# A state-space scan made from pairwise decays, transposed, in one transformer block's kernel

### What is the reference?

```python
def ssd_chunked(x, dt, a, bm, cm):          # chunks of 128; the 16 meta rows are the first chunk's only real rows
    a_cs = jnp.cumsum(adt, axis=-1)
    lmat = segsum_exp(a_cs)                 # exp(a_cs[l] - a_cs[s]) for s <= l, else 0
    cb = jnp.einsum('bclgn,bcsgn->bgcls', cc, bc)
    y_diag = jnp.einsum('bgcls,bgecls,bcsgep->bclgep', cb, lmat, xdt)
    decay_states = jnp.exp(a_cs[..., -1:] - a_cs)
    states = jnp.einsum('bcsgn,bgecs,bcsgep->bcgepn', bc, decay_states, xdt)
    chunk_decay = jnp.exp(a_cs[..., -1])
    def step(carry, inp):
        st, dec = inp
        return carry * dec[..., None, None] + st, carry
    _, prev = lax.scan(step, init, ...)
    y_off = jnp.einsum('bclgn,cbgepn,bgecl->bclgep', cc, prev, jnp.exp(a_cs))
    return (y_diag + y_off).reshape(b, length, h, p).astype(x.dtype)

def ssd_branch(z, xs, bm, cm, dt_raw, ...):
    ...                                     # convolution over time and silu give xs, bm, cm; dt = softplus
    y = ssd_chunked(...)[:, pad:]
    y = y + xh * d_skip[:, None]
    y = y.reshape(b, t, SSM_INNER) * jax.nn.silu(z)
    yg = rms_norm(y by groups of 512 channels, ssm_norm_g)
```

### Which lines change?

The states are gone. Each group now makes y transposed (channels on partitions, 256 tokens along the free axis) from three sources that act on all their targets through decays: the first token tile on 256 tokens, the second on 128, the meta rows on 256. z is projected transposed too (weights as the stationary operand), the gate, the sum and the norm work on channel rows, the sum of squares over channels is a matmul with ones, and nothing is turned back. The decays' arguments come from three `tensor_tensor` minima in place of single heads' `tensor_scalar`, and the subtraction moves into the bias of ACT's exp. The sums' load moves ahead of block Z2 and gets four small copies for the meta rows; x·D is folded into DVE's read of y.

```diff
             for n, name in enumerate(BLOCKS):
-                if name == "QI":
+                if name == "Z2":
                     sp.wait_ge(sums_out, 16)
                     load_sums(0)
                     load_sums(1)
...
-            def z_proj(g, t):
-                if g or t:
-                    pe.wait_ge(z_used, 2 * g + t)
+            def z_tile(g, j):
                 for k in range(KD):
-                    mm = pe.matmul(bank(7), hnT[:, k, real(t)], wslot(f"Z{g}")[:, k, :], start=(k == 0), stop=(k == KD - 1))
-                mm.then_inc(z_ps, 1)
+                    mm = pe.matmul(bank(6 + j // 2)[:, SEQ * (j % 2):SEQ * (j % 2) + SEQ], wslot(f"Z{g}")[:, k, P * j:P * j + P],
+                                   hnT[:, k, N_META:T_ALL], start=(k == 0), stop=(k == KD - 1))
+                if j % 2:
+                    mm.then_inc(z_ps, 1)
-            def y_diag(g, t):
...
+            def group_sums(g):
+                pe.wait_ge(ysq_sum, 2 * g + 2)
+                pe.wait_ge(xrow_ok, 3 * min(g + 2, GROUPS))
+                pe.matmul(bank(4)[:, 0:SEQ], ones, y_square[:, 0:SEQ], start=True, stop=True).then_inc(gsum_ps, 1)
+            def y_group(g):
...
+                for j in range(4):
+                    heads_of = [(o, 2 * j + o, slice(HD * (2 * j + o), HD * (2 * j + o) + HD)) for o in range(2)]
+                    out_ = [bank(j % 2)[64 * o:64 * o + 64, SEQ * (j // 2):SEQ * (j // 2) + SEQ] for o in range(2)]
...
+                    for o, h, hc in heads_of:
+                        pe.matmul(out_[o], xdt[:, 0, hc], decay0[:, h, :], start=True, stop=False)
...
+                    for o, h, hc in heads_of:
+                        pe.matmul(out_[o][:, P:SEQ], xdt[:, 1, hc], decay1[:, h, :], start=False, stop=False)
...
+                    for o, h, hc in heads_of:
+                        q, i = h % 4, h // 4
+                        mm = pe.matmul(out_[o], xdt_meta[32 * q:32 * q + N_META, HD * i:HD * i + HD],
+                                       decay_meta[32 * q:32 * q + N_META, i, :], start=False, stop=True)
                 mm.then_inc(yd_ps, 1)
             for g in range(GROUPS):
+                loaded(pe, f"Z{g}")
+                pe.wait_ge(*((z_used, 2 * g - 1) if g else (conv_ok, 20)))
+                z_tile(g, 0)
+                z_tile(g, 1)
                 if g:
                     pe.wait_ge(xrow_ok, 3 * g)
+                    pe.wait_ge(cb_copied, g)
+                    pe.wait_ge(groot_ok, g - 1)
+                else:
+                    pe.wait_ge(conv_ok, CONV_TILES)
+                    pe.wait_ge(xbc_ok, 4)
                 for t in range(RT):
                     for j in range(4):
                         mm = turn(bank(4 + t)[:, P * j:P * j + P], xbcT[:, 4 * g + j, real(t)])
                     mm.then_inc(xrow_ps, 1)
+                for i in range(2):
+                    for q in range(4):
+                        mm = pe.matmul(bank(2)[32 * q:32 * q + 32, HD * i:HD * i + HD], xbcT[:, 4 * g + 2 * i + q // 2, 0:32],
+                                       ident[:, HD * (q % 2):HD * (q % 2) + HD], start=True, stop=True)
...
+                for q in range(4):
+                    mm = pe.matmul(bank(2)[32 * q:32 * q + 32, P:P + SEQ], xbcT[:, 16 + g, 0:32], xbcT[:, 20 + g, N_META:T_ALL],
+                                   start=True, stop=True)
+                mm.then_inc(xrow_ps, 1)
...
+                    mm = pe.matmul(bank(3)[:, SEQ * t:SEQ * t + SEQ - P * t], xbcT[:, 16 + g, real(t)], xbcT[:, 20 + g, N_META + P * t:T_ALL],
                                    start=True, stop=True)
+                mm.then_inc(cb_ps, 1)
                 if g:
-                    pe.wait_ge(xrow_ok, 3 * g + 3)
-                    y_turn(g - 1)
...
+                    pe.wait_ge(z_used, 2 * g)
+                z_tile(g, 2)
                 if g:
+                    group_sums(g - 1)
+                z_tile(g, 3)
+                y_group(g)
...
+            def decay_exp(g, rows, first, last):
+                d = (decay0, decay1)[rows]
+                for h in range(first, last):
+                    i = act_f(d[:, h, :], d[:, h, :], ACT.Exp, bias=neg_acs[:, rows, GH * g + h:GH * g + h + 1])
+                i.then_inc(exp_ok, 1)
+            def squared(g):
+                act_e.wait_ge(y_ok, g + 1)
...
+                act_f(y_square, yT.rearrange("p j t -> p (j t)"), ACT.Square).then_inc(ysq_ok, 1)
+            def rooted(g):
+                act_e.wait_ge(gsum_ps, g + 1)
...
+                act_f(rstd_y, bank(4)[:, 0:SEQ], ACT.Sqrt, scale=1.0 / 512, bias=stat[:, 8:9]).then_inc(groot_ok, 1)
             for g in range(GROUPS):
+                decays(g)
+                if g:
+                    squared(g - 1)
...
+            def decay_args(g, n):
+                hs = slice(GH * g, GH * g + GH)
+                rows, first, last, col = ((0, 0, 4, 0), (1, 0, GH, P), (0, 4, GH, 0))[n]
...
+                if g:
+                    dve.wait_ge(yd_ps, g)
+                d = (decay0, decay1)[rows][:, first:last, :]
+                V.tensor_tensor(d, sums_bc[g % 2].rearrange("p (h c) -> p h c", h=GH)[:, first:last, col:SEQ],
+                                acs[:, rows, hs][:, first:last].unsqueeze(2).broadcast_to([P, last - first, SEQ - col]),
+                                ALU.min).then_inc(arg_ok, 1)
             for j in range(CONV_TILES):
...
+                if j in (21, 22, 23):
+                    decay_args(0, j - 21)
+            def decay_products(g):
+                dve.wait_ge(cb_ps, g + 1)
+                V.tensor_tensor(split(cb[:, 0:4 * P], 2)[:, :, 0:P], split(bank(3), 2)[:, :, 0:P],
+                                tri_le.unsqueeze(1).broadcast_to([P, 2, P]), ALU.mult).then_inc(cb_masked, 1)
...
+                for n, (d, c, width) in enumerate(((decay0[:, 0:4, :], cb[:, 0:SEQ], SEQ), (decay1, cb[:, SEQ:SEQ + P], P),
+                                                   (decay_meta, cb[:, 3 * P:3 * P + SEQ], SEQ), (decay0[:, 4:GH, :], cb[:, 0:SEQ], SEQ))):
+                    dve.wait_ge(exp_ok, 4 * g + n + 1)
+                    V.tensor_tensor(d, d, c.unsqueeze(1).broadcast_to([P, d.shape[1], width]), ALU.mult).then_inc(decay_ok, 1)
...
             for g in range(GROUPS):
+                if g:
+                    for n in range(3):
+                        decay_args(g, n)
+                    y_sum(g - 1)
+                decay_products(g)
+                gate_z(g, 0)
                 if g:
                     y_store(g - 1)
+                gate_z(g, 1)
+            y_sum(GROUPS - 1)
             y_store(GROUPS - 1)
```

More of the change, by code:

```diff
@@ L139, in build @@
     g2_cols = cols2[:, 16:24]
+    skip_col = [cols2[:, 24 + j:25 + j] for j in range(16)]
     def carver(region, start=0):
@@ L166, in build @@
     xbcT = split(carve(CONV_TILES * T_ALL), CONV_TILES)
[L167 to L173, removed]
+    yT = split(carve(4 * SEQ), 4)
     xr = split(carve(2 * 512), 2)
     xdt = split(carve(2 * 512), 2)
[L176 to L181, removed]
-    sums_bc = [carve(GH * SEQ), hrow.rearrange("p t d -> p (t d)")]
-    acs_rows = carve(SEQ)
[L184 to L191, removed]
+    decay1 = split(carve(GH * P), GH)
+    cb = carve(3 * P + SEQ)
+    sums_bc = [carve(GH * SEQ), hrow.rearrange("p t d -> p (t d)")]
+    sums_meta = [split(carve(2 * SEQ), 2) for _ in range(2)]
+    conv_acc_flat = carve(3 * T_ALL)
+    conv_acc = split(conv_acc_flat, 3)
+    decay_meta = split(conv_acc_flat[:, 0:2 * SEQ], 2)
+    xm, xdt_meta = conv_acc_flat[:, 512:640], conv_acc_flat[:, 640:768]
+    bc = split(carve(2 * 32), 2)
+    dt_x, dt_n, dt_e, dt_l, dtv, adt = (split(carve(96), 3) for _ in range(6))
+    ea_log = carve(32)
+    acs = split(carve(4 * 32), 4)
+    neg_acs = split(carve(2 * 32), 2)
+    acs_rows = carve(SEQ)
+    rstd_y = acs_rows
+    to_end = carve(32)
+    dt_meta, to_end_meta = carve(8), carve(8)
+    decay0 = split(last_slot[:, 0:GH * SEQ], GH)
+    y_square = last_slot[:, 2048:3072]
+    gated = last_slot[:, 3072:4096]
     carve = carver(arena)
@@ L389, in _ @@
                     g = 2 + int(name[1])
-                    sp.wait_ge(arg_ok, 4 * g - 4)
+                    sp.wait_ge(arg_ok, 3 * g - 3)
+                    sp.wait_ge(exp_ok, 4 * g - 4)
                     load_sums(g)
@@ L499, in _, with add_squares @@
             pool.wait_ge(vec_in, 16)
-            pool.wait_ge(dt_dve, 5)
+            pool.wait_ge(dt_act, 3)
+            def add_squares(g):
+                pool.wait_ge(ysq_ok, g + 1)
+                pool.tensor_tensor(y_square[:, 0:512], y_square[:, 0:512], y_square[:, 512:1024], ALU.add).then_inc(ysq_sum, 1)
+                pool.wait_ge(ysq_sum, 2 * g + 1)
+                pool.tensor_tensor(y_square[:, 0:256], y_square[:, 0:256], y_square[:, 256:512], ALU.add).then_inc(ysq_sum, 1)
             for g in range(GROUPS):
-                hs = slice(GH * g, GH * g + GH)
+                if g:
```

(195 more changed lines are left out.)

112 lines of the change are left out of this document (29 added, 83 removed).

### Where does the old version spend its time?

The page is one execution under the profiler, slowest core; times in us unless marked ns, Lnnn a source line. Parts: engine busy times, 40 slices in busy tenths (PEclk is TensorE's granted clock), DMA queues, the critical chain, the costliest instruction groups (busy, mean ns, idle before and its releaser), DMA issues.

```text
span 1476.1 us, 14479 instructions
## 1 busy us (share of the span) xinstructions
PE 1405.0 (95%) x5968; PEld 594.3 (40%) x5968; DVE 374.7 (25%) x880; ACT 222.8 (15%) x457; POOL 48.0 (3%) x37
## 2 busy tenths in 40 slices
PE   7999899998999999999899999999999999999997
PEld 6885554444444453333233333333333333333332
DVE  4656772503320122121121111111211111111111
ACT  2114332123320021010010001000100100100101
POOL 1503110000000000000000000000000000000000
PEclk9999899999999999999999999999999999999999
DMA  8443213063228358999999999999999999999995
GB/s 356 173 178 136 86 57 143 1 283 115 69 103 323 154 192 359 426 430 434 431 430 433 431 432 432 429 432 430 431 432 426 434 429 428 430 433 429 428 430 215
DMA packets 24542, 473.94 MB, mean 321 GB/s; under 512 B 3920, under 2 KB 4080, under 8 KB 5520
## 3 DMA queue, kind: packets, MB, share of 16 engines
q1 hardware_dynamic: 24448, 473.24, 76.5%
q10 hardware_dynamic: 48, 0.03, 0.0%
HBM read 472.18 MB, written 1.08 MB: 321 GB/s over the span
## 4 chain that ended last, share of the span: by engine, by line
PE 63%; DMA 31%; DVE 3%; ACT 1%; issue 1%; POOL 0%; SPq 0%; DVEq 0%; ACTq 0%; POOLq 0%
DMA weights<-in_w_gate_up_dram 30%; PE ps L967 21%; PE ps L653 7%; PE ps L551 6%; PE ps L991 5%; PE ps L733 4%; PE ps L741 4%; PE ps L525 2%; PE ps L576 2%; PE ps L846 2%; PE ps L824 2%; PE ps L1001 1%; PE ps L927 1%; DVE arena L1388 1%; PE ps L585 1%
## 5 line engine op out<-in xcount | busy, mean ns | idle before, releaser
L967 PE MATMUL ps<-weights,hnT 128*64 128x512 f32 x2000 | 451.5, 606 | 32.5 <-DMA weights<-in_w_gate_up_dram 32.5
L967 PEld LDWEIGHTS ps<-weights,hnT 128*64 128x64 f32 x2000 | 145.0, 139 | 323.2 <-issue 264.5
L991 PE MATMUL ps<-weights,hnT 128*64 128x512 f32 x1016 | 225.1, 596 | 0.7 <-ACT hnT L1070 0.7
L1070 ACT ACTIVATE hnT<-ps 128x512 f32<-128x512 f32 (+1 forms) x95 | 49.9, 525 | 785.8 <-PE ps L525 562.7
L1663 DVE TENSOR_SCALAR ssmT<-ps 128x512 f32<-128x512 f32 x32 | 22.1, 692 | 475.0 <-PE ps L967 475.0
L991 PEld LDWEIGHTS ps<-weights,hnT 128*64 128x64 f32 x1016 | 70.1, 137 | 132.9 <-issue 126.7
L653 PE MATMUL ps<-weights,hnT 128*128 128x512 f32 x224 | 98.0, 594 | 1.6 <-issue 1.6
L551 PE MATMUL ps<-hnT,weights 128*128 128x272 f32 x352 | 81.4, 393 | 0.0
L551 PEld LDWEIGHTS ps<-hnT,weights 128*128 128x128 f32 x352 | 66.8, 190 | 13.9 <-issue 0.4
L1070 ACT ACTIVATE arena<-ps 128x512 f32<-128x512 f32 (+6 forms) x89 | 40.6, 489 | 165.2 <-PE ps L653 85.0
L1001 PE MATMUL ps<-hnT 64*128 64x512 f32 x256 | 63.6, 615 | 0.8 <-DVE hnT L1690 0.8
(11 more groups left out here) (214 smaller groups left out, 956.3 us busy)
## 6 DMA issues: line engine op xcount, KB each, us to landing
weights<-in_w_gate_up_dram SPq DMA_DIRECT2D x53, 4096.0 KB, 20.5
weights<-in_w_down_dram SPq DMA_DIRECT2D x28, 4096.0 KB, 17.7
weights<-in_w_blocks_dram SPq DMA_DIRECT2D x28, 2048.0 KB, 8.3
weights<-in_w_gate_up_dram SPq DMA_DIRECT2D x6, 3072.0 KB, 16.9
weights<-in_w_gate_up_dram SPq DMA_DIRECT2D x8, 2048.0 KB, 8.6
weights<-in_w_down_dram SPq DMA_DIRECT2D x4, 2048.0 KB, 13.7
arena<-in_w_gate_up_dram SPq DMA_DIRECT2D x5, 1024.0 KB, 12.4
weights<-in_w_gate_up_dram SPq DMA_DIRECT2D x4, 1024.0 KB, 7.4
```

The source lines that it names most:

```text
L967: mm = pe.matmul(bank(4 + b)[64 * a:64 * a + 64, :], xe[:, 2 * (k % 4) + k // 4, :], w[:, FF * b + 512 * a:FF * b + 512 * a + 512], start= ...
L991: mm = pe.matmul(bank(7)[64 * c:64 * c + 64, :], actT[:, P * j + SLOTS * a:P * j + SLOTS * a + SLOTS], pair[kk % 2][:, 512 * c:512 * c + 5 ...
L1070: return nc.scalar.activation(o, i, ACT.Copy)
```

### What were the times without the change?

| what | value |
|---|---|
| time, median of 3 runs | 1478.39 us (1474.43 to 1478.57) |
| profiled execution | 1478.17 us, span 1476.1 us |
| busy share of the span | PE 95%, DVE 25%, ACT 15%, POOL 3% |
| chain of waits | PE 63%, DMA 31%, DVE 3%, ACT 1% |
| HBM read | 472.18 MB, 321 GB/s over the span |

### What was predicted before the run?

PE was taken to set the scan's pace (busy 26.3 of 28.3 us in the second group). At about 24 us a group, four groups save about 17 us and the start 2 more: likeliest 1459 us, range 1450 to 1469.

### Did it help?

Faster: a run takes 1.8% less time than it did.

The changed kernel took 1449.58 us (median of four; 1448.05 to 1450.57) beside 1477.68 us for the kernel before: a ratio of 0.9816, 95% interval 0.9805 to 0.9828, 28.1 us less. The forecast was 1459 us, with a range that began at 1450, so the time lies just under its edge.

A forecast was written before the change was run, and what follows sets the result against it.

The forecast's parts named there:

- the scan's saving moves everything behind it: After the scan: what the scan saves should move everything after it, the experts' weight stream included; attention is PE-bound too.
- the new group: Each scan group: about 24 us with the transposes that stay, four groups saving about 17 us.
- the start: Start of the scan, where z now runs while decays are prepared: 2 us more saved.
- z: z projection in each scan group: keeps its columns, 14.4 us a group.
- the four pairs of y products: Added in each scan group: four pairs of heads over 256, 128 and 256 columns, pairs overlapping, about 4.5 us.
- the meta rows' turns and products with C: Added PE work in each scan group: about 2 us more.
- the sum of squares: Added PE work in each scan group: 0.5 us.
- the turns of x and C·B: Each scan group: the 24 us included transposes that stay, without a size of their own; the sum left room for 2.6.
- What the forecast listed as taken away: Each scan group: decay products 4.5 us, four state products 6, turning back y and B about 1.5, idle time 2.
- The low clock: PE in the scan: the low granted clock, 0.92, may persist around small matmuls; no price given.
- the four state products: Taken from each scan group: four products of 512 columns, estimated at 6 us together.
- The way in which it could have ended slower: Next decays late after whole y, plus unpaired y products and half clock: 31 us a group, 1488 us; slower 0.03.

### Why the direction was right and the gain larger than forecast

**The main cause.** PE no longer waits in the scan, and so its clock no longer falls: that is about 18.8 of the 26.6 us by which the scan got shorter. The parts, from the traces and two runs:

| part of the scan's 26.6 us | us | from |
|---|---|---|
| PE's idle time | 10.1 | 116.03 − 105.93 us in the trace before, none after |
| PE's low clock | 8.7 | 105.93 us busy before, less the 97.2 that the same work is estimated to take at full clock |
| PE's work | 7.8 | 97.2 − 89.4 us |

The 97.2 us come from the kernel before with eight matmuls put into its waits, where the clock stayed at 1.00 and PE was busy for 104.05 us, less the 6.8 us that eight such matmuls cost when they were put into the changed kernel. That filled kernel was 5.4 us faster than the kernel before although it did more. And with two z tiles moved ahead of the C·B products, the changed kernel, with no work added, went back to 1479.2 us: 10.2 us of waits and 18.0 of slow clock.

**Where the waits went.** The scan's loop from y through DVE, ACT and POOL to the next y still exists, and DVE is still busy 17.9 us a group (21.3 before). Before, the loop had PE steps in its middle (two of the four state products, y in two halves, a z half between them), so each group paid for DVE's part and PE's part in turn. Now y is one block, and all four z tiles (14.0 us) and the turns lie between one y and the next, over DVE's and ACT's work. No wait of PE is left, at PE's 22.5 us a group. DVE's part lost something too: the arguments in the old loop took 6.46 us a group beside POOL's products and 1.66 with POOL idle, and the new ones (three minima, 1.22 us each) run before POOL's products begin. What that alone gave, no run shows.

**That the scan's saving moves everything behind it,** the experts' weight stream included, was right: attention took 255.3 us in both and began 27.7 us earlier, and from there to the end the traces differ by 2.2 us of 1250.

**The step that was mis-sized** was the new group: forecast at about 24 us, measured 22.47. The old groups averaged 28.57 us (28.3 to 28.9), so a group saved 6.1 us and not 4.3, and four saved 24.4 and not 17. The start and the end of the scan gave the remaining 2.2, against 2 forecast for the start. Term by term: z was put at 14.4 us, its busy time, which counts ends that overlap the next work, and held the chain for 14.0; the four pairs of y products were put at 4.5 and took 5.5; the meta rows' turns and products with C, put at 2, took 0.8; the sum of squares 0.43, put at 0.5; the turns of x and C·B 1.7 where the sum left room for 2.6. The y products cost more because at 256 columns a pair's instructions came every 0.145 us, not the 0.11 that half of the 512-column cadence (0.226) would be. What the forecast listed as taken away (decay products, state products, turns and idle time, 14.0 us) was also too large together: taken from 28.3 it leaves less than z alone, and nothing for the turns and C·B that stay.

**The low clock was treated as a risk instead of a term.** The forecast priced the new group at cadences near full clock and said beside it that 0.92 might persist around small matmuls; it gave neither a price. Part of the clock stood in its sum as work: the four state products, put at 6 us a group, were busy 5.9 in the kernel before and 4.3 in the one with filled waits. That the forecast came near with the main term partly booked as work was in part luck. The changed scan is full of small matmuls (64 output columns, 16 rows, turns) and had 1.00 throughout; the same matmuls with waits between them, with two z tiles moved, had 0.85. What goes with the fall is the waits: in the trace before, waits of 1.09 and 0.96 us around a 1.09 us product stood ahead of a clock of 0.50 while PE was fully busy again. This agrees with the Trainium skill, page "TensorE: Matmul & The Clock Gate", section "What's actually happening": the gate passes half or all of the 2.4 GHz clock by how busy TensorE has been recently, and the default is the slow state.

**The way in which it could have ended slower**, decay products that come late after all of y, was the right thing to fear: with the z tiles moved y waited for those products, and that cost 29.6 us, 1479.2 us beside the 1488 named (about 29 us a group beside 31; y's pairs of heads stayed paired there). In the changed kernel it is avoided with two to three us to spare. In the second group DVE's product for the last heads ends at 146.42 us and y needs it in its second half, from 149.35 on; POOL's last product ends at 145.35 and is needed from 147.39 on.

**What stayed uncertain.** How much each single part of the new form (no states, y transposed, z tiles in between) contributes to the loop's new shape was not measured apart. With only DVE's arguments shortened the kernel before got 4.6 us slower, so such arguments are not the cause by themselves.

### What carries over to other kernels?

Where TensorE waits a microsecond or two in every turn of a loop, look at the clock that is granted to the stretch behind the wait and price that too: here 10 us of waits went with 9 us of slow clock in the kernel before and with 18 in the changed kernel with its z tiles moved. Independent work (here z tiles) belongs between the step that others must answer and the step that needs the answer; here its place was worth as much as the whole rewrite. Before shortening one engine's step, look at which wait ends just ahead of it, and at what the new form of the step does to that one.

### What did the runs show of the hardware?

- Matmuls whose results nobody reads, put into TensorE's waits, made a kernel faster: eight 128x512 products more, 5.4 us less, with the granted clock of the scan at 1.00 instead of 0.91.
- No long wait is needed for a fall: in the trace before, two waits of 1.09 and 0.96 us stood ahead of the third group's stretch at 0.50, and one of 0.97 us ahead of the first group's. Other waits of that size left the clock at 1.00: 1.44 us at the scan's start in the same trace, and up to 1.0 us ahead of the z halves in the kernel with filled waits. What sets the two apart is not shown.
- VectorE and GpSimd slow each other: a minimum of two SBUF operands over 512 columns took 0.69 us alone and 1.49 us beside a GpSimd product, which itself went from 1.04 to 1.49. The Trainium skill, page "SBUF — State Buffer", section "Who interferes with whom", says that a VectorE instruction with two SBUF inputs contends with a GpSimd instruction that reads SBUF; the trace agrees. In the changed kernel the same GpSimd products took 1.90 us beside VectorE's 1024-column products (1.04 where they ran ahead of those, with the z tiles moved), without a cost, since PE had z tiles to do. In the kernel before it was VectorE alone that gave way: eight `tensor_scalar` of 128x128 took 6.46 us beside GpSimd's products and 1.66 without them, while the products took 1.04.
- A reciprocal of 128x256 on VectorE took 1.74 us, more than three times a `scalar_tensor_tensor` of the same size (0.48 us).
